# Hybrid decoder layer on eight cores: backward prefix in PSUM, 114-token chunks, pool mixer moved, blockwise weights, tile-wise ends

**Trace summary.** One profiled execution on the slowest core, in us unless ns is written; L12 is line 12 of the kernel. 1 busy time (PEld: TensorE's weight loads), 2 busy tenths in 40 slices (PEclk: granted clock), 3 DMA queues, 4 the chain that ended last, 5 costly groups with the idle time before them and its releaser, 6 DMA issues.

```text
span 2118.1 us, 35931 instructions; the slowest of 8 cores (2105.3 to 2118.1 us)
## 1 busy us (share of the span) xinstructions
PE 1892.5 (89%) x11916; PEld 1104.9 (52%) x11916; DVE 1030.9 (49%) x1603; ACT 701.4 (33%) x1290; POOL 502.3 (24%) x556
## 2 busy tenths in 40 slices
PE   0899999986799999989936999999999999999990
PEld 0355555543466666646613666666666664444440
DVE  0144444443645555556695666656665662112128
ACT  0366666651145555532251222222222220000004
POOL 2433333330122232110000111111111114444420
PEclk9999999997899999969957999999999999999995
DMA  9922022245554475065909787878787857777653
GB/s 110 137 45 39 3 41 36 37 69 79 53 59 41 41 70 51 1 105 120 145 1 218 71 80 71 80 72 80 72 79 72 79 51 98 99 97 116 97 73 158
DMA packets 366661, 161.33 MB, mean 76 GB/s; under 512 B 285264, under 2 KB 356048, under 8 KB 366480
## 3 DMA queue, kind: packets, MB, share of 16 engines
q0 software_dynamic: 356464, 124.28, 53.9%
q1 hardware_dynamic: 10016, 34.78, 5.2%
HBM read 266.51 MB, written 16.78 MB: 134 GB/s over the span
## 4 chain that ended last, share of the span: by engine, by line
PE 84%; DVE 7%; issue 4%; DMA 2%; POOL 1%; ACT 1%; DVEq 0%; ACTq 0%; POOLq 0%; SPq 0%
PE ps_bank L259 81%; DVE sb_arena L288 5%; PE ps_bank L263 3%; DMA x1s<-sb_arena 1%; DMA sb_arena<-xT 1%; POOL sb_arena L114 1%; ACT sb_arena L274 1%; DVE sb_arena L279 1%; DVE sb_arena L285 1%; DVE sb_Sst L285 0%; DVE sb_arena L281 0%; DVEq L160 0%; POOL sb_arena L281 0%; ACT L274 0%; POOL sb_arena L288 0%
## 5 line engine op out<-in xcount | busy, mean ns | idle before, releaser
L259 PE MATMUL ps_bank<-sb_arena 128*128 128x342 bf16 (+6 forms) x10824 | 1798.0, 324 | 162.9 <-DMA sb_arena<-w_in 56.7
L259 PEld LDWEIGHTS ps_bank<-sb_arena 128*128 128x128 bf16 (+1 forms) x10824 | 1031.2, 98 | 935.6 <-issue 231.8
L274 ACT ACTIVATE sb_arena<-ps_bank 128x342 f32<-128x342 f32 (+9 forms) x648 | 347.6, 580 | 702.8 <-PE ps_bank L259 697.8
L274 ACT ACTIVATE sb_arena<-sb_arena 128x384 f32<-128x384 f32 (+8 forms) x518 | 272.1, 548 | 605.7 <-DVE sb_arena L285 552.7
L288 DVE TENSOR_TENSOR sb_arena<-sb_arena 128x384 f32<-128x384 f32 (+7 forms) x339 | 273.8, 832 | 86.0 <-ACT sb_arena L274 61.1
L285 DVE SCALAR_TENSOR_TENSOR sb_Sst<-sb_Sst,sb_arena,ps_bank 128x128 f32<-128x128 f32 x512 | 177.4, 346 | 201.0 <-PE ps_bank L259 159.6
L285 DVE SCALAR_TENSOR_TENSOR sb_arena<-sb_arena,sb_vec 128x1024 f32<-128x1024 f32 (+2 forms) x200 | 241.2, 1206 | 18.4
L114 POOL DMA_DIRECT2D sb_arena<-w_up x88 | 101.0, 1149 | 619.5 <-PE ps_bank L259 613.6
L288 POOL TENSOR_TENSOR sb_arena<-sb_arena 128x512 f32<-128x512 f32 (+5 forms) x144 | 151.7, 1073 | 354.9 <-PE ps_bank L259 205.6
L281 DVE TENSOR_SCALAR sb_arena<-sb_arena,sb_vec 128x1024 f32<-128x1024 f32 x104 | 106.8, 1030 | 234.7 <-ACT sb_arena L274 215.9
L285 DVE SCALAR_TENSOR_TENSOR sb_arena<-sb_arena,ps_bank 128x384 f32<-128x384 f32 (+2 forms) x80 | 45.4, 592 | 286.0 <-PE ps_bank L259 286.0
(11 more groups left out here) (30 smaller groups left out, 112.3 us busy)
## 6 DMA issues: line engine op xcount, KB each, us to landing
sb_arena<-w_up POOLq DMA_DIRECT2D x88, 512.0 KB, 6.8
sb_arena<-w_in POOLq DMA_DIRECT2D x48, 512.0 KB, 11.7
sb_arena<-w_down POOLq DMA_DIRECT2D x176, 128.0 KB, 3.5
sb_arena<-xT POOLq DMA_DIRECT2D x5, 2048.0 KB, 14.9
sb_arena<-xT SPq DMA_DIRECT2D x16, 544.0 KB, 5.0
sb_arena<-w_out POOLq DMA_DIRECT2D x4, 2048.0 KB, 20.3
x1s<-sb_arena SPq DMA_DIRECT2D x16, 512.0 KB, 7.3
sb_arena<-x1s SPq DMA_DIRECT2D x16, 512.0 KB, 5.7
```

The lines of the kernel that those rows point to most:

```text
L259: P.op("pe", lambda e: e.matmul(out, lhsT, rhs, start=start, stop=stop), reads=[lhsT, rhs], writes=[out])
L274: P.op("act", lambda e: e.activation(out, in_, func, scale=scale, **kw), reads=rd, writes=[out])
```

**Timings so far.**

- time, median of 2 runs: 2143.28 us (2143.23 to 2143.32)
- the profiled execution's own time: 2119.79 us
- its span, slowest core: 2118.1 us (cores 2105.3 to 2118.1)
- TensorE busy: 1892.5 us, 89% of the span, 11916 matmuls
- VectorE, ScalarE, GpSimd busy: 1030.9, 701.4, 502.3 us
- mean granted TensorE clock: 0.948
- the chain that ended last, by engine: PE 84%, DVE 7%, issue 4%, DMA 2%
- DMA packets: 366661, of which 285264 under 512 B; 161.33 MB

**Reference program.**

```python
proj = x @ w_in[l]                       # (2, 4096, 2048) @ (2048, 5120)
u_pool, q, f_logit, v, gate = ...        # 1024 columns each
a_out = pool_mixer(u_pool, ...)          # trailing means over 2/4/8/16 tokens minus token, 256x256 map per group
# 8 heads, dk = dv = 128, in chunks:
f = lb + (1 - lb) * sigmoid(f_logit); k = 1 - f
b = cumsum(log f)                        # within the chunk
o = (q * exp(b)) @ S + scores(q, k, decay) @ v
S = exp(b_last) * S + (k * exp(b_last - b)).T @ v
b_out = rms_norm(o) * g_norm * silu(gate)
mix = concat([a_out, b_out]) @ w_out[l]  # 2048 x 2048
x = layer_norm(ALPHA * x + mix)
u = conv3(x @ w_up)                      # 2048 x 11264, causal depthwise conv, width 3
x = layer_norm(ALPHA * x + (silu(u[:, :5632]) * u[:, 5632:]) @ w_down)
```

**Modification.** The prefix tiles are taken from the last to the first. `carry` holds, for each head and channel, the log decay summed over all tiles taken so far, so that each key is scaled at once by its decay up to the end of the prefix, and all products of a head are added up in one PSUM region; the state is copied to SBUF once. v of the prefix is projected with the tokens as output rows, so that only k is transposed, in blocks of 128 tokens. The core's own part has 1026 tokens (a halo of 2) in 9 chunks of 114, v of all of it is projected with tokens as rows in the first six ticks (18 products of 512 columns), and q and gate are projected in later ticks than f. The pool mixer follows the last recurrence step. The weights and x are laid out by the host in the blocks in which they are read. The last 6 output blocks of the output projection and the last 3 of the down projection run tile by tile, with the LayerNorm of a tile behind it, and the last tile of the down projection has 128 tokens. The order of the up projection's first two block pairs is tile by tile. Dependence tracking takes strided views as separate regions.

```diff
-PRE_TILES = [(0, 512), (512, 1024), (1024, 1536), (1536, 2048), (2048, 2560), (2560, 3008)]
-MAIN_TILES = [(0, 384), (384, 768), (768, 1088)]
+TO = 1024
+HALO = 2
+PADW = 15
+L = TO + HALO
+LX = L + PADW
+NPT = 6
+NT = 3
+TN = L // NT
+CPT = 3
+CL = TN // CPT
+CM = CL // 2
+NCH = NT * CPT
...
-    xT_h = dram("xT", [D, SEQ])
-    w_in_h = dram("w_in", [D, 5120])
+    xp_h = dram("xp", [NPT * 128, 16 * 512])
+    wf_h = dram("wf", [8 * 128, 2048])
+    wv_h = dram("wv", [2 * 128, 8192])
+    wu_h = dram("wu", [NFF * 128, 4096])
+    wd_h = dram("wd", [16 * 128, NFF * 128])
...
+    load_xp(0, 0)
+    load_wf(0)
+    for q in range(1, 4):
+        load_xp(0, q)
+    load_wv(0, 0)
+    load_wv(0, 1)
+    for h in range(1, 4):
+        load_wf(h)
...
+    def s0(st):
+        h, n = st["h"], st["w"]
+        tA, tF = R(RSIG, st), R(RLF, st)
+        pf = proj(lambda k: Wf[:, h, k, :], xs(st), n)
+        act(tA[:, 0:n], pf[:, 0:n], AF.Exp, scale=-1.0)
         act(tA[:, 0:n], tA[:, 0:n], AF.Ln, bias=1.0)
         act(tA[:, 0:n], tA[:, 0:n], AF.Exp, scale=-1.0)
+        act(tF[:, 0:n], tA[:, 0:n], AF.Ln, bias=lbt[:, h:h + 1], scale=lbt[:, 8 + h:9 + h])
+        if st["kind"] == "p":
+            b, s = h % 4, h // 4
+            pv = proj(lambda k: Xp[st["n"]][:, k, 128 * b:128 * (b + 1)], lambda k: Wv[:, s, k, :], 512)
+            cp("dve", Vt[st["n"] % 2][:, b, 512 * s:512 * (s + 1)], pv[:, :])
...
+    def s2(st):
...
+        if st["kind"] == "p":
+            tt("dve", carry[:, h:h + 1], carry[:, h:h + 1], tB[:, n - 1:n], ALU.add)
+            act(tH[:, 0:n], tB[:, 0:n], AF.Exp, scale=-1.0, bias=carry[:, h:h + 1])
+            return
...
+    def s4a(st):
+        kb, kt = R(RKB, st), R(RKT, st)
+        bT = banks[3].bitcast(BF16)
+        if st["kind"] == "p":
+            for b in range(4):
+                tr(bT[:, 128 * b:128 * (b + 1)], kb[:, 128 * b:128 * (b + 1)])
+            cp("act", kt[:, 0:512], bT[:, 0:512])
...
+    def s4b(st):
+        h = st["h"]
+        kt = R(RKT, st)
+        if st["kind"] == "p":
+            bS = banks[4 + h // 4]
+            vt = Vt[st["n"] % 2]
+            last = st["n"] == NPT - 1 and h % 4 == 3
+            for b in range(4):
+                mm(bS[:, 128 * (h % 4):128 * (h % 4 + 1)], kt[:, 128 * b:128 * (b + 1)],
+                   vt[:, b, 128 * h:128 * (h + 1)], start=False, stop=(last and b == 3), skip=True)
+            if last:
+                cp("dve", Sst[:, 512 * (h // 4):512 * (h // 4 + 1)], bS[:, :])
+            return
+        t = st["t"]
+        kb, qb, el, Sbf = R(RKB, st), R(RQB, st), R(REL, st), R(RSB, st)
         Sh = Sst[:, h * 128:(h + 1) * 128]
...
+    TICK = [(s4a, 4), (s6, 6), (s3, 3), (s2, 2), (s1, 1), (s3q, 3), (s6d, 6), (s0, 0), (s4b, 4), (s5g, 5), (s5a, 5)]
...
+    def v_main(c, s):
+        t0, t1 = CHUNKS[c]
+        pv = proj(lambda k: Xm[:, k, PADW + t0:PADW + t1], lambda k: Wv[:, s, k, :], 512, m=CL)
+        cp("dve", Vm[0:CL, c, 512 * s:512 * (s + 1)], pv[0:CL, :])
...
+            if fn is s0 and m >= 0:
+                for _ in range((4, 4, 4, 2, 2, 2)[m] if m < 6 else 0):
+                    v_main(*vjobs.pop(0))
+                pj = t - NST
+                if pj >= 0:
+                    pool_proj(pj)
+                    if pj + 4 < 8:
+                        load_wpl(pj + 4)
+                    if pj % 2 == 0 and pj >= 2:
+                        pool_mix(pj - 1)
...
+    def ln1_apply(t):
+        t0, t1 = TILES[t]
+        s_ = slice(t0, t1)
+        ln_coef(acc1[:, s_], acc2[:, s_], rs[:, s_], nb[:, s_], TN)
+        for d in range(16):
+            tt("dve", z1[d][:, s_], z1[d][:, s_], rs[:, s_], ALU.mult)
+            tt("pool" if d % 2 else "dve", z1[d][:, s_], z1[d][:, s_], nb[:, s_], ALU.add)
+            act(x1T[:, d, s_], z1[d][:, s_], AF.Identity, bias=vec[:, V_B1 + d:V_B1 + d + 1],
+                scale=vec[:, V_G1 + d:V_G1 + d + 1])
...
+    load_wu(0)
+    for t in range(NT):
+        for d in range(16 - N_LATE, 16):
+            load_xrl(d, t)
+            bk = pbank()
+            out_mm(bk, d, t, KORD)
+            t0, t1 = TILES[t]
+            stt(z1[d][:, t0:t1], XRT[(d + t * N_LATE) % 3], ALPHA, bk[:, 0:TN], ALU.mult, ALU.add)
+            ln_stats(z1[d][:, t0:t1], acc1[:, t0:t1], acc2[:, t0:t1], SQ1[sqi[0] % 2], False)
+            sqi[0] += 1
+        if t == 0:
+            ln1_apply(0)
...
+    ln1_apply(1)
+    NEARLY = 2
+    for t in range(2):
+        for p in range(NEARLY):
+            for half in range(2):
+                up_mm(p, half, t)
+        if t == 0:
+            ln1_apply(2)
...
+    F_TILES = [(0, 512), (512, 896), (896, 1024)]
+    N_FIN = 3
...
+    for ti, (t0, t1) in enumerate(F_TILES):
+        n = t1 - t0
+        for d in range(16 - N_FIN, 16):
+            bk = pbank()
+            for k in range(NFF):
+                mm(bk[:, 0:n], WD[d % 3][:, k, :], hT[:, k, t0:t1], start=(k == 0), stop=(k == NFF - 1))
+            down_evac(d, t0, t1, bk)
+        ln_coef(ac1[:, t0:t1], ac2[:, t0:t1], rs2[:, 0:n], nb2[:, 0:n], n)
+        for q in range(4):
+            for d in range(4 * q, 4 * q + 4):
+                zz = z2[:, d, t0:t1]
+                tt("dve", zz, zz, rs2[:, 0:n], ALU.mult)
+                tt("pool" if d % 2 else "dve", zz, zz, nb2[:, 0:n], ALU.add)
+                act(zz, zz, AF.Identity, bias=vec[:, V_B2 + d:V_B2 + d + 1], scale=vec[:, V_G2 + d:V_G2 + d + 1])
+            P.dma("sp", outT_h.rearrange("(d p) t -> p d t", p=128)[:, 4 * q:4 * q + 4, t0:t1],
+                  z2[:, 4 * q:4 * q + 4, t0:t1], out_sem[4 * ti + q], reads=[z2[:, 4 * q:4 * q + 4, t0:t1]], final=True)
```

More of the change, by code:

```diff
@@ L202, with build_program @@
 NV = 456
-ARENA_BYTES = 200704
[L205 to L211, removed]
+B_OFF = 0
+B_SIZE = 16 * L * 2
+C_OFF = B_OFF + B_SIZE
+C_SIZE = 32768
+H_OFF = C_OFF + C_SIZE
+A_OFF = H_OFF
+D_OFF = A_OFF + 32768
+E_OFF = D_OFF + 16 * LX * 2
+T_OFF = E_OFF + NCH * 2048
+ARENA_BYTES = 200704
+LAG = 7
+N_LATE = 6
+def build_program():
     nc = bass.Bass("TRN2", target_bir_lowering=False)
@@ L294, in cp, with load @@
             P.op(eng, lambda e: e.tensor_copy(out, in_), reads=[in_], writes=[out])
[L296 to L303, removed]
+    def load(dst, src, sem, queue="pool"):
+        P.dma(queue, dst, src, sem, writes=[dst])
     csem = P.dma_sem("const")
[L306 to L309, removed]
+    for dst, src in ((vec, vec_h), (ident, ident_h), (mask, mask_h)):
+        P.dma("sp", dst[:], src, csem, writes=[dst[:]])
     P.dma("sp", invc[:], invc_h.partition_broadcast(128), csem, writes=[invc[:]])
@@ L312, in build_program @@
     for o_ in P.ops["sp"]:
[L313 to L317, removed]
+        o_.val = P.dma_cnt[id(csem)]
+    Wf = bv(A_OFF, 16384).rearrange("p (h k c) -> p h k c", h=8, c=128)
+    Wv = bv(B_OFF, 16384).rearrange("p (s k c) -> p s k c", s=2, c=512)
@@ new lines, in build_program @@
+    RBB = ring(2048, 3, "f")
+    RKP = ring(2048, 3, "f")
+    RH = ring(2048, 2, "f")
+    RKB = ring(1024, 2, "b")
+    RKT = ring(1024, 2, "b")
+    shared = off[0]
+    Vt = [bv(shared + 8192 * i, 4096).rearrange("p (b v) -> p b v", v=1024) for i in range(2)]
+    assert shared + 16384 <= ARENA_BYTES
+    RTE = ring(TB, 1, "f")
+    RQ = ring(TB, 2, "f")
+    RQB = ring(TB // 2, 3, "b")
+    REL = ring(32, 4, "f")
+    RSB = ring(CPT * 256, 2, "b")
+    RG = ring(TB, 2, "f")
+    RSG = ring(TB, 2, "f")
@@ new lines, in build_program, with R @@
+    RSQ = ring(TB, 2, "f")
+    RRL = ring(TB, 2, "f")
+    RTO = ring(TB, 1, "f")
+    assert off[0] <= ARENA_BYTES, off[0]
+    SCM = [scmb[:, 512 * i:512 * i + TN] for i in range(3)]
+    pring = dict(ids=[0, 1, 2, 6, 7], i=0)
+    def pbank():
+        b = banks[pring["ids"][pring["i"] % len(pring["ids"])]]
+        pring["i"] += 1
+        return b
+    def R(rg, st):
+        return rg[st["i"] % len(rg)]
+    steps = []
+    for n in range(NPT):
+        for h in range(NH):
+            steps.append(dict(kind="p", i=len(steps), h=h, n=n, w=512))
@@ L405, in proj @@
+    NPRE = len(steps)
+    for h in range(NH):
+        for t in range(NT):
+            steps.append(dict(kind="m", i=len(steps), h=h, t=t, w=TN))
+    NST = len(steps)
+    def proj(lhs, rhs, n, m=128):
         bk = pbank()
         for k in range(NK):
-            mm(bk[:, 0:n], w(k), st["xk"](k), start=(k == 0), stop=(k == NK - 1))
+            mm(bk[0:m, 0:n], lhs(k), rhs(k), start=(k == 0), stop=(k == NK - 1))
         return bk
-    def R(ringbuf, st):
-        return ringbuf[st["i"] % len(ringbuf)]
@@ L413, in stage0, with xs @@
[L413 to L423, removed]
+    def xs(st):
+        if st["kind"] == "p":
+            return lambda k: Xp[st["n"]][:, k, :]
+        t0, t1 = TILES[st["t"]]
+        return lambda k: Xm[:, k, PADW + t0:PADW + t1]
@@ new lines, in s6, with s6d @@
+    def s6(st):
+        if st["kind"] == "p":
+            return
+        n = st["w"]
+        rl = R(RRL, st)
+        bM = pbank()
```

(223 more changed lines are left out.)

745 lines of the change are left out of this document (243 added, 502 removed).

**Outcome.** Change in run time: -9.1%.

The change made the kernel faster: 1943.24 us in the median, against 2125.85 us for the kernel before in the same runs. The ratio is 0.9095 (95% interval 0.9055 to 0.9136). That is 183 us by the medians and 189 by the spans of the profiled executions, where 300 were forecast. The profiled execution took 1930.46 us, and its slowest core had a span of 1928.8 us against 2118.1.

What follows compares the result with a forecast made beforehand. The prediction took TensorE to bound nearly all stages and summed the work it is spared and the gaps that close: about 280 to 310 us, taken as 300. It forecast 1843 us, range 1790 to 1895.

Steps and rivals of the forecast that it cites:

- the terms for the start and the prefix: Start: first product needs two blocks instead of a whole tile, 25 us saved; prefix: about 1 us a step, 50 over 48.
- The pool stage run dense, 60 us: Pool mixer: moved behind the recurrence with its data loaded, it runs without idle time and fills the drain, 60 us saved.
- the recurrence 5 to 6 us a head, 45 in all: Main recurrence, 41.2 us a head before: 3% fewer columns and half the chunks save 5 to 6 a head, 45 in all.
- the output projection 6: Output projection: 62 fewer tokens save 6 us.
- The first LayerNorm hidden behind the up projection but for a short wait, 65 us: First LayerNorm: idle time and low clock cost about 80 us; hidden behind the up projection, 65 are saved.
- VectorE's 49 us behind the last matmul shrunk to a 128-token tile and its backlog, 36 us, less 6 for short matmuls: Tail of the kernel: VectorE's work after the last matmul shrinks, 36 us saved, less 6 for short matmuls.
- the way to slower: Most steps: loads queued on GpSimd arrive late, TensorE waits and its clock falls; 300 us lost, about 2160 us; slower 0.01.

**Why the prediction was wrong.**

It named the direction, and forecast 1843 us where 1943.24 were measured: 300 us saved against 183 by the medians and 189 by the spans. Four terms erred, by 40, 23, 31 and 19 us; the terms for the start and the prefix held.

The main cause of the gain, and the only large part of it that was tested, is what the prediction said of the prefix: TensorE is busy there all the time, and a step lost 12 transposes and 4 small products. A full step fell from 8.57 to 7.35 us. With 16 such instructions put back, and the state left in PSUM, a step took 8.68 us and the kernel 64 us more. The forecast of 50 us for the prefix met the 51 measured partly by luck. It took 1 us a step in all 48 steps, but 40 steps gained 1.22 us and the last eight, which had been short ones of 448 tokens, 0.2 to 0.4. The start was forecast at 25 us and gave 26. With x and the weights alone put back in the reference's layout, the prefix ended 14 us later and the kernel took 30 us more; most of the rest came at the down projection (19 us), where the kernel before had loaded small pieces, so the layout there keeps the new large blocks from being late.

**The pool stage run dense, 60 us; the recurrence 5 to 6 us a head, 45 in all; the output projection 6.** Together they gave 71 us and not 111. Two steps failed here. The first was to count only instructions in the recurrence and to take it as dense as before. The new order in a tick (the slice of time in which each stage of the software pipeline runs once) put the mean of the squares, a float32 matmul, right behind the transposes, while the squares that it reads come from ScalarE behind the three activations of the gate. So TensorE stood 1.72 us in a tick of 10.33 us. With that one stage moved behind the projection of q the tick was 8.37 us and the kernel 34 us faster, which makes 105 of the 111.

The second is that the pool stage did not run dense. It had been idle for 36 of 136 us, and kept 27. The wait of 18.5 us for x went, as forecast, but the waits for VectorE stayed: 15.5 us before, 17.6 after. VectorE's window sums of 1.25 us each stand ahead of its reading of the small pool products. That cause is read from the trace and was not tested. By an estimate from the like ticks, 25.1 us a head and 7.9 for its share of the v products (288 of them at the prefix's 0.219 us each), against 41.2 us before, the recurrence without the new wait gives 66 us and not 45, and the pool stage and the output projection about 40 and not 66. So the near agreement of 105 and 111 is in part luck.

**The first LayerNorm hidden behind the up projection but for a short wait, 65 us.** 42 were saved, and hardly any of it by hiding, which is the step that failed. Applied behind the whole output projection the LayerNorm cost 4 us more. Its elementwise work on VectorE and GpSimd sets the start of the up projection in either order: the dense run of matmuls began 53 us behind the end of the output projection, and 90 us in the kernel before. The wait of 16.42 us for w_up that the profile shows there did not hold the stage: with the weights loaded ahead, and four blocks run tile by tile in place of six, TensorE came to wait for x1, and the kernel gained 0 to 2 us. What the change did take away is likely the store of x1. The kernel before made a float32 copy on VectorE, ahead of the first convolutions in its queue, and its chain waits three times for the copy's buffers (25.6 us in all):

```profile
1115.39 8.52 DMA x1s<-sb_arena
1124.89 10.19 DMA x1s<-sb_arena
1136.06 6.87 DMA x1s<-sb_arena
```

The new kernel stores the normalised values as they lie, and has no such piece in its chain. No run put that store back alone, so this cause is read from the trace and not shown.

**VectorE's 49 us behind the last matmul shrunk to a 128-token tile and its backlog, 36 us, less 6 for short matmuls.** The tail fell from 59 to 37 us, but down projection and LayerNorm together took 1 us more than before. The step that failed is counting the tail alone. The sums of each tile stand in VectorE's and GpSimd's queues behind the LayerNorm of the tile ahead, so TensorE waited 12.30 us in front of its last products. The short matmuls themselves cost about 1 us (29.5 us for the blocks of 384 and 128 tokens against 28.6 for one of 512). With the LayerNorm behind everything the kernel took only 10 us more. That stage was then 378 us, 11 more than in the kernel before, and 9 of these are a longer tail (68 us against 59): with one of four operations moved to GpSimd and in shorter blocks, the elementwise work became slower, 2.88 us for what had taken 2.46.

**"The sum is about 280 to 310 us; I take 300".** The listed terms add up to 281. The rounding added 19 us that no row carried. The time for the way to slower, 2160 us, is not the forecast plus its 300 us either, which is 2143.

That way to slower did not occur: after the start TensorE waited for loads only 16.4 us at w_up and 3.6 us at w_down.

**What to carry to other kernels.**

Where one engine is busy all the time, count its instructions: 16 fewer in a step were forecast at about 1 us and gave 1.22. A gap is another matter: write down whose queue holds the work that fills it, and in what order. Splitting a LayerNorm by tiles hides nothing if the engine that does it is full there, and moving one stage a few places back in the order of a software pipeline's tick was worth 34 us here.

A wait that the profile names is worth its length only if what comes next is ready. Ask what the engine would wait for afterwards; here a wait of 16.4 us was taken away and 0 to 2 us gained.

**What the runs showed of the hardware.**

- Sharing elementwise work between VectorE and GpSimd did not make it faster: two blocks of 512 tokens took 2.88 us with one of four operations on GpSimd, and the same elements as one block of 1024 tokens took 2.46 us on VectorE alone. VectorE stood idle for 1.32 us beside each of GpSimd's additions of 1.58 us.
- Small TensorE instructions cost what their columns do not tell: 12 transposes and 4 products of 128 columns made a step 1.33 us longer, 0.083 us each on average, while the 128-column products of the last down tile took 0.060 us each (132 in 7.91 us).
- More than eleven times as many packets for the same bytes (406018 against 35010) cost TensorE nothing in the dense part of the up projection, at a DMA share of 0.87, but made the wait at the second block of w_down 23.24 us in place of 3.61.
